# Page sums of a two-layer decoder trunk: four tokens added on VectorE ahead of a quarter-width TensorE sum

## The chip, the cores and the metric

The kernel runs as one program on one core of a Trainium2 chip. The metric is the device time of one execution in microseconds (us). A measurement is a set of such executions, and its median is compared.

## What is computed

One inference step of a two-layer trunk over 520 rows: 512 prompt positions and 8 samples of one token each. The model width is 2048, everything is fp32. The even layer is one wide projection and two mixers, the odd layer is attention with a compressed, a selected and a windowed branch. The part that the change touches is the input of the compressed branch: every sample has 2048 past tokens in 16 pages of 128 tokens (a row of a page is 512 key and 512 value numbers), and the branch wants the mean over each 64-token block.

```
def even_layer(x, pool_prefix, pos, norm_g, w_in, v_gain, w_s, b_s, w_pool, pool_scale, w_out):
    h = rmsnorm(x, norm_g)
    u, v, z_a, p, z_b = split_cols(h @ w_in, EVEN_SPLITS)
    v = rmsnorm(v.reshape(b, t, A_HEADS, A_HEAD_DIM), v_gain...)
    a = gmlp_mix(u, v, w_s[:, :l, :l], b_s[:, :l]) * jax.nn.silu(z_a)
    m = pool_mix(p, pool_prefix, pos, w_pool, pool_scale) * jax.nn.silu(z_b)
    y = x + (jnp.concatenate([a, m], axis=-1) @ w_out).astype(x.dtype)
...
    full_cmp = jnp.concatenate([past(pool_cmp), kv_cmp], axis=1)     # past(pool) = pool[page_table]
    means = blocks(kv_cmp).astype(jnp.float32).mean(axis=2)          # blocks of CMP_BLOCK = 64 tokens
```

## The kernel before

A **weight tile** is 128 output columns of a projection. TensorE multiplies it with all 520 rows of activations in two halves `b` of 260 rows, each over 16 slices `k` of the contraction. To keep fp32 accuracy, weights and activations are split into a rounded high part and the remainder, and each slice takes three products (`main`, L370), so a half is 48 matmuls. Tiles of the program are numbered: the projection into the even layer is tiles 0 to 39, in 4 groups `i` of 10 tiles `c` in the order v, u, za, v, u, za, p, p, zb, zb (`EV`); the projection out of it is tiles 40 to 55; the odd layer follows.

Each tile passes through four engines. SyncE (SP) issues the load of its weights into one of two buffers `RAW` (`load_w`). ScalarE copies them, rounded, to `WH` (`split_hi`, L352) as soon as TensorE is through with the tile that used that buffer, which is the tile before last. VectorE subtracts the remainder into `WL` (`split_lo`, L357). TensorE then runs `main`. ScalarE empties the two result banks (`evac_act`, L383 and L385, or L1302 to L1305), and starts `split_hi` of the next tile right behind. So while TensorE multiplies tile c, ScalarE and VectorE split tile c+1. Every engine takes its instructions in program order; what stands in this order on VectorE in one tile is `split_lo` of the next tile and then the work of the even layer (`norm_v`, `add_bias`, `gate_a`, `pool_chain`, `gate_m`), which follows the end of a tile.

The **page sums** ride along in these 40 tiles. In each of the first 8 tiles of a group SP loads four pages, one of each of four sets (`page_units`), each as 128 tokens on the 128 partitions, 512 columns of keys (`kv` 0) and 512 of values (`kv` 1). TensorE sums them with a 0/1 matrix scaled by 1/64 (`page_blocks`), four fp32 matmuls of 512 columns for each `kv`, one in each group of 32 output columns of the array (`page_sums`, L823). The burst for `kv` 0 stands in the middle of the first half of the tile's matmuls (behind slice 11), that for `kv` 1 in the second half. At the end of a group ScalarE copies the sums out and writes them to memory with one transfer for each `kv` (`stage_means`). The loops over the groups are loops of the program on SP, ScalarE and VectorE, and written out on TensorE.

Behind tile 39 the two last results of the pool mixer are gated on VectorE (`gate_m`), and only then ScalarE and VectorE split the 16 slices of activations for tile 40 (`split_act_act`, `split_act_dve`), slice by slice, with TensorE following in the first half of the tile.

Of the kernel before, what the change touches and what calls it, by code (L numbers as in the profile page):

```python
# [19 lines left out]
F32 = mybir.dt.float32  # L20
F32R = mybir.dt.float32r
BF16 = mybir.dt.bfloat16
I32 = mybir.dt.int32
ALU = mybir.AluOpType
# [35 lines left out]
def _lay_consts():  # L60
# [31 lines left out]
    bm = np.zeros((P, 46))  # L92
    bm[p, 14 + p // 64] = 1.0 / 64
# [28 lines left out]
def build(nc, I, O, xT_scr, x1_scr, szT_scr, means_scr, qT_scr, kT_scr):  # L122
    ctx = ExitStack()
    with ctx:
# [66 lines left out]
        DI8, o = at("diag8", o, [P, NS])  # L191
        PGT, o = at("cmp_pages", o, [P, 2, 4, 512])
        BM, o = at("page_blocks", o, [P, 46])
# [166 lines left out]
        def main(pe, n, half, between=None, split=None):  # L360
# [3 lines left out]
            for b in range(2):  # L364
                wait(pe, evac[b], n + 1)
                for k in range(KT):
                    if split is not None and b == 0:
                        pe.wait_ge(sem("lo_done"), KT * split + k + 1)
                    for q, (w_, x_) in enumerate(((WH, HH), (WH, HL), (WL, HH))):
                        ins = nc.tensor.matmul(MP[:, b, 0:HALF], w_[:, slot, k, :], x_[:, k, b * HALF:(b + 1) * HALF],  # L370
                                               start=(k == 0 and q == 0), stop=(k == KT - 1 and q == 2))
# [108 lines left out]
        def _(sp):  # L480
# [14 lines left out]
            def page_units(i, c):  # L495

                pages = [page_at(nc.sync, "cache_cmp_kv", 32 * i + 8 * s4 + c) for s4 in range(4)]
                for kv in range(2):
                    wait(sp, sem("pages_used"), 16 * i + 2 * c + kv + 1)
                    for s4 in range(4):  # L500
                        nc.sync.dma_start(PGT[:, kv, s4], pages[s4][:, kv * 512:(kv + 1) * 512]).then_inc(
                            sem(f"pages_landed{kv}"), 16)

            sp.wait_ge(sem("table_landed"), 16)
            with sp.Fori(0, PG) as i:
                for c, (kind, e) in enumerate(EV):
                    n, half = tile_no(N_EVEN_IN, 10, i, c)
                    col = nc.sync.snap(EV_COL[kind] + (2 * i + e) * P, min_val=0, max_val=4992)
                    load_w(sp, n, half, w_even[:, :, bass.ds(col, P)])
                    if c >= 2:  # L510
                        page_units(i, c - 2)
# [53 lines left out]
            for kv in range(2):  # L565
                sp.wait_ge(sem(f"means_out{kv}"), 16 * PG + 16)
# [154 lines left out]
        def _(pe):  # L721
# [95 lines left out]
            def page_sums(i, c, kv):  # L817

                wait(pe, sem(f"pages_landed{kv}"), 64 * (8 * i + c) + 64)
                if c == 0:  # L820
                    wait(pe, sem(f"means_staged{kv}"), i + 1)
                for s4 in range(4):
                    ins = nc.tensor.matmul(Y[32 * s4:32 * s4 + 32, kv, :], BM[:, 14 - 2 * c:46 - 2 * c],  # L823
# [1490 lines left out]
```

## Time and profile before

| | before |
|---|---|
| median of 3 runs | 2226.86 us (2226.35 to 2229.04) |
| the profiled execution: its time, and its span in the trace | 2225.52 us, 2223.9 us |
| TensorE matmuls busy | 2124.3 us (96%) |
| VectorE busy, ScalarE busy, GpSimd busy | 824.4 us, 738.2 us, 402.8 us |
| granted TensorE clock, mean | 0.978 |
| bytes moved by DMA, mean rate | 369.88 MB, 166 GB/s |

The span is the stretch from the first to the last instruction of the trace; the time is 1.6 us more. "Busy" is the time in which an engine had an instruction of its own running. Matmuls are pipelined, so their durations overlap and the number of one does not say how far apart they start. The granted clock is the share of full speed that TensorE was given; 1.0 is 2.4 GHz, 0.5 is 1.2 GHz.

### The profile page before, as it was taken

What the parts mean: (1) busy time and instruction counts of PE and PEld (TensorE: products, weight loads), DVE (VectorE), ACT (ScalarE), POOL (GpSimd) and SP (SyncE); (2) the same over time, 40 slices, a digit from 0 to 9 for tenths busy, and PEclk for the clock granted to TensorE, in tenths of its full rate; (3) what the DMA queues carried; (4) which work ended last, traced back from release to release, by engine and by line L of the source; (5) the groups of instructions that cost most, each with busy time, mean ns of one, the idle gap of its engine ahead of it and who ended that gap; (6) DMA issues with size and microseconds to landing.
All of it is one profiled execution on the core that took longest, in us unless ns stands there. A gap on an engine that the chain in (4) does not pass through costs nothing.

```text
span 2223.9 us, 47460 instructions
## 1 busy us (share of the span) xinstructions
PE 2124.3 (96%) x17752; PEld 1885.1 (85%) x17752; DVE 824.4 (37%) x1230; ACT 738.2 (33%) x1211; POOL 402.8 (18%) x570
## 2 busy tenths in 40 slices
PE   3799999999999997999999999999999989999999
PEld 2689889898889996999999999988877755558999
DVE  4524233242243335322333332333333356775221
ACT  3322112222131223222222233455554445564221
POOL 2010101101000000542343555011222110000000
PEclk7799999999999997999999999999999999999999
DMA  7565766657724453555543335678888641113442
GB/s 242 176 204 156 238 199 196 203 164 232 221 80 140 142 178 108 153 152 174 159 148 96 112 102 161 209 254 290 277 278 296 220 126 48 48 29 103 121 137 81
DMA packets 374978, 369.88 MB, mean 166 GB/s; under 512 B 17793, under 2 KB 289354, under 8 KB 374034
## 3 DMA queue, kind: packets, MB, share of 16 engines
q1 hardware_dynamic: 338562, 287.25, 43.0%
q0 software_dynamic: 20640, 63.51, 8.6%
q10 hardware_dynamic: 15616, 16.98, 2.2%
q8 instruction: 101, 1.65, 0.3%
q14 instruction: 59, 0.48, 0.1%
HBM read 335.67 MB, written 49.21 MB: 173 GB/s over the span
## 4 chain that ended last, share of the span: by engine, by line
PE 86%; DVE 5%; DMA 3%; issue 2%; SPq 1%; ACT 1%; POOLq 0%; ACTq 0%; POOL 0%; DVEq 0%
PE main L370 57%; PE main L933 7%; PE acc L823 3%; PE aux L1141 3%; PE aux L1014 3%; PE main L1184 2%; PE aux L1027 2%; PE acc L1209 2%; PE acc L1076 1%; DMA v_ring<-cache_sel_kv 1%; PE aux L873 1%; PE acc L1058 1%; DVE act_lo L681 1%; DVE a_max L2023 1%; SPq L558 1%
## 5 line engine op out<-in xcount | busy, mean ns | idle before, releaser
L370 PE MATMUL main<-act_hi,w_hi 128*128 128x260 f32 x3584 | 1036.5, 289 | 32.6 <-DVE act_lo L681 17.1
L370 PE MATMUL main<-act_hi,w_lo 128*128 128x260 f32 x3584 | 1017.3, 284 | 0.0
L370 PE MATMUL main<-act_lo,w_hi 128*128 128x260 f32 x3584 | 1017.2, 284 | 0.0
L370 PEld LDWEIGHTS main<-act_hi,w_hi 128*128 128x128 f32 x3584 | 679.6, 190 | 98.6 <-issue 70.9
L370 PEld LDWEIGHTS main<-act_lo,w_hi 128*128 128x128 f32 x3584 | 680.9, 190 | 0.2
L370 PEld LDWEIGHTS main<-act_hi,w_lo 128*128 128x128 f32 x3584 | 680.7, 190 | 0.0
L357 DVE TENSOR_TENSOR w_lo<-w_raw,w_hi 128x2048 fp32r<-128x2048 f32 x128 | 295.6, 2310 | 287.6 <-ACT w_hi L352 283.0
L352 ACT CAST w_hi<-w_raw 128x2048 fp32r<-128x2048 f32 x128 | 243.9, 1906 | 53.4 <-issue 24.9
L933 PE MATMUL main<-act_hi,w_hi 128*128 128x260 f32 x512 | 163.4, 319 | 0.0
L933 PE MATMUL main<-act_hi,w_lo 128*128 128x260 f32 x512 | 146.0, 285 | 0.0
L933 PE MATMUL main<-act_lo,w_hi 128*128 128x260 f32 x512 | 145.7, 285 | 0.0
L1490 ACT COPY sel_k_t<-aux 128x512 f32<-128x512 f32 x160 | 92.0, 584 | 153.4 <-PE aux L1014 149.3
L383 ACT COPY head_t<-main 128x260 f32<-128x260 f32 x80 | 30.1, 376 | 332.4 <-PE main L370 330.2
L933 PEld LDWEIGHTS main<-act_hi,w_hi 128*128 128x128 f32 x512 | 97.2, 190 | 27.1 <-issue 26.9
L2255 POOL DMA_DIRECT2D v_ring<-cache_sel_kv x128 | 68.8, 538 | 280.3 <-PE acc L1076 225.7
L1014 PE MATMUL aux<-ident,k_ring 128*128 128x128 f32 x640 | 97.0, 274 | 1.9 <-DMA k_ring<-cache_sel_kv 1.9
L933 PEld LDWEIGHTS main<-act_lo,w_hi 128*128 128x128 f32 x512 | 97.7, 191 | 0.0
L933 PEld LDWEIGHTS main<-act_hi,w_lo 128*128 128x128 f32 x512 | 97.5, 190 | 0.0
L1752 DVE TENSOR_REDUCE head_ss<-head_sq 128x5 f32<-128x640 f32 x28 | 23.0, 822 | 186.3 <-ACT head_sq L1386 186.3
L1184 PE MATMUL main<-probs_t,v_static 128*128 128x512 f32 (+3 forms) x256 | 89.8, 440 | 1.8 <-ACT probs_t L1538 1.8
L1141 PE MATMUL aux<-k_t,q_cmp 128*128 128x128 f32 (+3 forms) x256 | 90.2, 439 | 0.7 <-ACTq L1517 0.7
L2205 POOL TENSOR_TENSOR head_rows<-head_rows,qk_gain 128x640 f32<-128x640 f32 x28 | 84.5, 3017 | 32.4 <-DVE head_rows L1754 32.4
(286 smaller groups left out, 2093.8 us busy)
## 6 DMA issues: line engine op xcount, KB each, us to landing
cmp_pages<-cache_cmp_kv SPq DMA_DIRECT2D x256, 256.0 KB, 3.8
w_raw<-w_in_odd SPq DMA_DIRECT2D x56, 1024.0 KB, 5.6
w_raw<-w_in_even SPq DMA_DIRECT2D x40, 1024.0 KB, 5.7
k_ring<-cache_sel_kv SPq DMA_DIRECT2D x128, 256.0 KB, 4.0
v_ring<-cache_sel_kv POOLq DMA_DIRECT2D x128, 256.0 KB, 4.9
w_raw<-w_out_even SPq DMA_DIRECT2D x16, 1024.0 KB, 6.7
win_kv_sample_out<-state_win_kv SPq DMA_DIRECT2D x8, 2044.0 KB, 10.0
w_raw<-w_out_odd SPq DMA_DIRECT2D x15, 1024.0 KB, 7.1
```

Source lines behind the costliest of these rows:

```text
L352: nc.scalar.copy(WH[:, slot], RAW[:, slot]).then_inc(w_hi, 1)
L357: nc.vector.tensor_tensor(WL[:, slot], RAW[:, slot], WH[:, slot].bitcast(F32), ALU.subtract).then_inc(w_split, 1)
L370: ins = nc.tensor.matmul(MP[:, b, 0:HALF], w_[:, slot, k, :], x_[:, k, b * HALF:(b + 1) * HALF], start=(k == 0 and q == 0), stop=(k == KT ...
L823: ins = nc.tensor.matmul(Y[32 * s4:32 * s4 + 32, kv, :], BM[:, 14 - 2 * c:46 - 2 * c], PGT[:, kv, s4, :], start=(c == 0), stop=(c == 7))
L933: ins = nc.tensor.matmul(MP[:, b, 0:HALF], w_[:, n % 2, k, :], x_[:, k, b * HALF:(b + 1) * HALF], start=(k == 0 and r == 0), stop=(k == KT ...
L1014: ins = nc.tensor.transpose(X[:, j % 2, h * P:(h + 1) * P], KR[:, g % 8, h * P:(h + 1) * P], ident[:])
L1027: ins = nc.tensor.matmul(X[32 * g:32 * g + 32, 2 + p % 2, 0:2 * P], QP[:, smp, g, :], SKT[:, (10 * smp + p) % 3, g, :], start=True, stop=True)
L1141: nc.tensor.matmul(X[:, w % 4, 0:(j + 1) * P], QC[:, e, j * P:(j + 1) * P], KTS[:, br, i, 0:(j + 1) * P], start=True, stop=False)
L1184: ins = nc.tensor.matmul(o_[:, m * P:SEQ], VB[:, i % 2, br, m, :], PT_[:, br, m, m * P:SEQ], start=(br == 0 and m == 0), stop=False)
L1490: nc.scalar.copy(SKT[:, g // 2 % 3, :, (j % 2) * P:(j % 2 + 1) * P], X[:, j % 2, :].rearrange("p (g t) -> p g t", g=KV)).then_inc(sem("k_e ...
L2205: pseq2.do(nc.gpsimd.tensor_tensor(kn, kn, GQ[:, gain].unsqueeze(1).to_broadcast([P, 5, P]), ALU.mult))
L2255: nc.gpsimd.dma_start(VR[:, g % 8], page[:, 512:1024]).then_inc(sem(f"v_landed{g // 2 % 4}"), 16)
```

## The change

A page is loaded in another layout: its 128 tokens lie as four neighbouring tokens on each of 32 partitions, and four pages fill the 128 partitions (one transfer for each page, as before). VectorE adds the four tokens of a partition in two instructions for each `kv`: 1024 elements onto 1024, then 512 onto 512 (`add_pages`). TensorE then has a quarter of the rows to sum: four matmuls of 128 columns, each in another group of output columns. The page work moves from the first 8 tiles of a group to tiles 1 to 8, and the bursts stand behind slice 14 of a half. `add_pages` stands on VectorE right behind `split_lo`. The loops over the groups are written out on SP, ScalarE and VectorE too, and the sums go to memory in 7 transfers for each `kv`.

The second part concerns tile 40. The first four slices of its activations are split during tiles 38 and 39 into a buffer of their own (`HF`, in the place of the page buffer), the others no longer wait for the last gate except the very last slice, and TensorE takes tile 40 in groups of four slices, both halves of a group in turn (`main_grouped`).

```
-    bm[p, 14 + p // 64] = 1.0 / 64
+    bm[p, 8 + p // 16] = 1.0 / 64
...
+        def main_grouped(pe, n, half, split):
+            wait(pe, w_split, n + 3)
+            for k0 in range(0, KT, FIRST):
+                for b in range(2):
+                    if k0 == 0:
+                        wait(pe, evac[b], n + 1)
+                    for k in range(k0, k0 + FIRST):
+                        if b == 0:
+                            pe.wait_ge(sem("lo_done"), KT * split + k + 1)
+                        for q, (w_, x_) in enumerate(operands(slot, k, True)):
+                            ins = nc.tensor.matmul(MP[:, b, 0:HALF], w_, x_[:, b * HALF:(b + 1) * HALF],
...
+                    for r in range(4):
+                        src = pages[r][:, kv * 512:(kv + 1) * 512].rearrange("(p j) c -> p j c", j=4)
+                        nc.sync.dma_start(PGT[32 * r:32 * r + 32, kv], src).then_inc(sem(f"pages_landed{kv}"), 16)
...
-                for s4 in range(4):
-                    ins = nc.tensor.matmul(Y[32 * s4:32 * s4 + 32, kv, :], BM[:, 14 - 2 * c:46 - 2 * c],
-                                           PGT[:, kv, s4, :], start=(c == 0), stop=(c == 7))
+                pe.wait_ge(sem(f"pages_added{kv}"), 2 * (8 * i + u) + 2)
+                for q in range(4):
+                    at_ = 32 * ((group + q) % 4)
+                    ins = nc.tensor.matmul(Y[at_:at_ + 32, kv, q * P:(q + 1) * P], BM[:, 8 - 8 * low:40 - 8 * low],
+                                           PGT[:, kv, 0, q * P:(q + 1) * P], start=(low == 0), stop=(low == 1))
...
-                        if c < 8 and step in (11, 27):
-                            page_sums(i, c, step // KT)
+                        if 1 <= c <= 8 and step in (14, 30):
+                            page_sums(i, c - 1, step // KT)
...
+                for q in range(4):
+                    nc.scalar.dma_start(means_scr[i, 0:P - 32 * q, cols], dst[32 * q:P, q * P:(q + 1) * P]).then_inc(
...
+                        if i == PG - 1:
+                            for k in range(FIRST):
+                                nc.scalar.copy(HF[:, k, 0], A[:, k, :]).then_inc(sem("hi_done"), 1)
...
+            def add_pages(i, c, kv):
+                g = 8 * i + c - 1
+                dve.wait_ge(sem(f"pages_landed{kv}"), 64 * g + 64)
+                nc.vector.tensor_tensor(PGT[:, kv, 0:2], PGT[:, kv, 0:2], PGT[:, kv, 2:4], ALU.add).then_inc(
+                    sem(f"pages_added{kv}"), 1)
+                dve.wait_ge(sem(f"pages_added{kv}"), 2 * g + 1)
+                nc.vector.tensor_tensor(PGT[:, kv, 0], PGT[:, kv, 0], PGT[:, kv, 1], ALU.add).then_inc(
...
                     split_lo(dve, nn, nhalf)
+                    add_pages(i, c, 0)
+                    add_pages(i, c, 1)
                     if kind == "u":
                         norm_v(i, e)
```

VectorE's queue in a tile u and the tile za behind it, before: the last rows of a u tile (`norm_v`), then `split_lo` and the bias of the za tile. `w_lo`, `w_hi`, `w_raw` are the split weights, `aux` a result bank.

```order
L1634 TENSOR_REDUCE v_sumsq<-chain_75 128x5 [waits v_sq]
L324 ISA [waits v_rstd,s_ready]
L1639 TENSOR_TENSOR v_norm<-aux,v_rstd 128x640 [waits gv_out]
L324 REGISTER_ALU
L357 TENSOR_TENSOR w_lo<-w_raw,w_hi 128x2048 [waits w_hi]
L324 REGISTER_ALU
L1646 ISA [waits s_ready]
L1646 TENSOR_TENSOR act<-aux,b_spatial 128x512
```

The same place of the changed kernel:

```order
L1675 TENSOR_REDUCE v_sumsq<-chain_75 128x5 [waits v_sq]
L1680 TENSOR_TENSOR v_norm<-aux,v_rstd 128x640 [waits gv_out,s_ready,v_rstd]
L360 TENSOR_TENSOR w_lo<-w_raw,w_hi 128x2048 [waits w_hi]
L1752 TENSOR_TENSOR cmp_pages<-cmp_pages 128x1024 [waits pages_landed0]
L1755 TENSOR_TENSOR cmp_pages<-cmp_pages 128x512 [waits pages_added0]
L1752 TENSOR_TENSOR cmp_pages<-cmp_pages 128x1024 [waits pages_landed1]
L1755 TENSOR_TENSOR cmp_pages<-cmp_pages 128x512 [waits pages_added1]
L1687 TENSOR_TENSOR act<-aux,b_spatial 128x512 [waits s_ready]
```

Four additions now stand between the subtraction for the next tile and the tile's own bias.

TensorE's queue around the first burst of a tile, before (`acc` is the bank of the page sums) and of the changed kernel:

```order
L370 MATMUL main<-act_hi,w_lo 128x260
L823 MATMUL acc<-cmp_pages,page_blocks 32x512 [waits pages_landed0]
L823 MATMUL acc<-cmp_pages,page_blocks 32x512 x3
L370 MATMUL main<-act_hi,w_hi 128x260
L370 MATMUL main<-act_lo,w_hi 128x260
```

```order
L395 MATMUL main<-act_hi,w_lo 128x260
L853 MATMUL acc<-cmp_pages,page_blocks 32x128 [waits means_staged0,pages_added0]
L853 MATMUL acc<-cmp_pages,page_blocks 32x128 x3
L395 MATMUL main<-act_hi,w_hi 128x260
L395 MATMUL main<-act_lo,w_hi 128x260
```

The burst waited for a transfer; it now waits for VectorE's second addition, and the rest of the tile's matmuls stand behind it.

## Rows read from the trace of the kernel before

**Rows 1.** The page, part 4: the chain that ended last, by line.
```profile
PE main L370 57%; PE main L933 7%; PE acc L823 3%; PE aux L1141 3%; PE aux L1014 3%; PE main L1184 2%; PE aux L1027 2%; PE acc L1209 2%; PE acc L1076 1%; DMA v_ring<-cache_sel_kv 1%; PE aux L873 1%; PE acc L1058 1%; DVE act_lo L681 1%; DVE a_max L2023 1%; SPq L558 1%
```

**Rows 2.** Groups by line, 0 to 720 us: count, busy us, mean ns, idle before.
```profile
L823 PE MATMUL acc<-cmp_pages,page_blocks 128*32 128x512 f32 x512 | 69.9, 619 | 5.1 <-DMA cmp_pages<-cache_cmp_kv 5.1
```

**Rows 3.** Timeline, PE, one burst: start us, duration us, engine, line, operation.
```profile
133.96 0.28 PE L370 MATMUL main<-act_hi,w_lo 128*128 128x260 f32 x1
134.18 1.06 PE L823 MATMUL acc<-cmp_pages,page_blocks 128*32 128x512 f32 x8
135.17 0.39 PE L370 MATMUL main<-act_hi,w_hi 128*128 128x260 f32 x1
135.39 0.28 PE L370 MATMUL main<-act_lo,w_hi 128*128 128x260 f32 x1
```

**Rows 4.** Groups by line and shape, VectorE, 0 to 720 us.
```profile
L357 DVE TENSOR_TENSOR w_lo<-w_raw,w_hi 128x2048 fp32r<-128x2048 f32 x47 | 107.6, 2289 | 113.9 <-ACT w_hi L352 113.5
L701 DVE TENSOR_TENSOR sq_sum<-sq_sum,sq 128x520 f32<-128x520 f32 x19 | 13.3, 699 | 1.6
```

**Rows 5.** Timeline, VectorE, the last gate and tile 40 (idle time before, releaser).
```profile
647.07 0.70 DVE L1703 TENSOR_TENSOR act<-act,silu_z 128x520 f32 x1 [0.26 <-DVE act L1698]
648.46 9.86 DVE L712 TENSOR_TENSOR act_lo<-act,act_hi 128x520 fp32r<-128x520 f32 x16 [0.69 <-ACT act_hi L707]
...
664.78 0.43 DVE L1737 TENSOR_TENSOR act<-main,residual 128x260 f32<-128x260 f32 x1 [3.93 <-PE main L370]
```

**Rows 6.** Timeline, VectorE, subtractions during tiles 11, 12, 13, 17 and 18.
```profile
238.35 2.29 DVE L357 TENSOR_TENSOR w_lo<-w_raw,w_hi 128x2048 fp32r<-128x2048 f32 x1 [12.66 <-ACT w_hi L352]
255.29 2.28 DVE L357 TENSOR_TENSOR w_lo<-w_raw,w_hi 128x2048 fp32r<-128x2048 f32 x1
268.29 2.28 DVE L357 TENSOR_TENSOR w_lo<-w_raw,w_hi 128x2048 fp32r<-128x2048 f32 x1
...
329.41 2.29 DVE L357 TENSOR_TENSOR w_lo<-w_raw,w_hi 128x2048 fp32r<-128x2048 f32 x1
343.26 2.29 DVE L357 TENSOR_TENSOR w_lo<-w_raw,w_hi 128x2048 fp32r<-128x2048 f32 x1
```

**Rows 7.** Timeline, PE, first bursts (`kv` 0) of tiles 11, 12, 13 and 17.
```profile
240.06 1.07 PE L823 MATMUL acc<-cmp_pages,page_blocks 128*32 128x512 f32 x8
254.50 1.07 PE L823 MATMUL acc<-cmp_pages,page_blocks 128*32 128x512 f32 x8
269.49 1.06 PE L823 MATMUL acc<-cmp_pages,page_blocks 128*32 128x512 f32 x8
326.63 1.06 PE L823 MATMUL acc<-cmp_pages,page_blocks 128*32 128x512 f32 x8
```

**Rows 8.** Timeline, ScalarE, emptying the first half of tiles 11 and 18.
```profile
242.91 0.38 ACT L383 COPY u_t<-main 128x260 f32<-128x260 f32 x1 [4.70 <-PE main L370]
...
342.37 0.39 ACT L385 ACTIVATE silu_z<-main 128x260 f32<-128x260 f32 x1 [3.38 <-PE main L370]
```

**Rows 9.** Timeline, PE, tile 1.
```profile
95.81 1.94 PE L823 MATMUL acc<-cmp_pages,page_blocks 128*32 128x512 f32 x8 [4.23 <-DMA cmp_pages<-cache_cmp_kv]
97.68 0.58 PE L370 MATMUL main<-act_hi,w_hi 128*128 128x260 f32 x1
```

**Rows 10.** Stretches of tile 1: length, busy of each engine, granted clock (PEclk), DMA share.
```profile
93.00:94.00 1.00, 0.00 (x0) 0.00 (x0) 0.00 (x0) 0.00 (x0) 0.00 (x0) 0.75 0.96 295
...
99.00:100.00 1.00, 1.00 (x6) 1.00 (x6) 0.00 (x0) 0.00 (x0) 0.00 (x0) 0.50 1.20 294
100.00:101.00 1.00, 1.00 (x9) 1.00 (x9) 0.00 (x0) 0.31 (x1) 0.00 (x0) 0.84 1.13 326
```

**Rows 11.** Timeline, PE, the last pool product ahead of tile 40.
```profile
643.87 1.91 PE L813 MATMUL aux<-pool_diff,w_pool_group 128*128 128x260 f32 x8
```

**Rows 12.** Timeline, ScalarE's queue, the transfer of the value sums behind tile 38.
```profile
633.56 0.34 ACTq L1313 DMA_DIRECT2D means_scr<-v_t  x1
```

**Rows 13.** Timeline, VectorE, the subtraction of tile 40's weights.
```profile
636.33 2.29 DVE L357 TENSOR_TENSOR w_lo<-w_raw,w_hi 128x2048 fp32r<-128x2048 f32 x1 [1.82 <-ACT w_hi L352]
```

More of the change, by code:

```diff
@@ L358, in split_lo, with operands, main @@
                                     ALU.subtract).then_inc(w_split, 1)
-        def main(pe, n, half, between=None, split=None):
+        def operands(slot, k, first):
+            hi, lo = (HF[:, k, 0], HF[:, k, 1]) if first and k < FIRST else (HH[:, k], HL[:, k])
+            return (WH[:, slot, k], hi), (WH[:, slot, k], lo), (WL[:, slot, k], hi)
+        def main_grouped(pe, n, half, split):
+            slot = half[1]
+            wait(pe, w_split, n + 3)
[8 more added lines that the diff above has]
+                            ins = nc.tensor.matmul(MP[:, b, 0:HALF], w_, x_[:, b * HALF:(b + 1) * HALF],
+                                                   start=(k == 0 and q == 0), stop=(k == KT - 1 and q == 2))
+                    if k == KT - 1:
+                        ins.then_inc(mm_done, 1)
+        def main(pe, n, half, between=None, split=None, first=False):
             slot = half[1]
@@ L852, in out_even @@
                     if first and c == 0:
+                        main_grouped(pe, n, half, 1)
                         pe.wait_ge(sem("y_used"), 9)
-                        main(pe, n, half, None, 1)
                     else:
-                        main(pe, n, half)
+                        main(pe, n, half, first=True)
             out_even(0, True)
@@ L1327, in copy_tail @@
                 nc.scalar.copy(TLS[:], X[0:NS, 1, 0:P]).then_inc(sem("tail_copied"), 1)
-            with act.Fori(0, PG) as i:
+            for i in range(PG):
                 for c, (kind, e) in enumerate(EV):
@@ L1336, in _ @@
                         if e == 0:
[L1337 removed]
+                            wait(act, sem("means_out1"), 112 * i + 16)
                         evac_act(act, n, VT)
@@ L1703, in gate_m @@
                 nc.vector.tensor_tensor(a, a, SZ[:], ALU.mult).then_inc(sem("z_used"), 1)
+            def add_pages(i, c, kv):
+                if not 1 <= c <= 8:
+                    return
+                g = 8 * i + c - 1
[4 more added lines that the diff above has]
+                nc.vector.tensor_tensor(PGT[:, kv, 0], PGT[:, kv, 0], PGT[:, kv, 1], ALU.add).then_inc(
+                    sem(f"pages_added{kv}"), 1)
             dve.wait_ge(sem("xT_out"), 16)
-            with dve.Fori(0, PG) as i:
+            for i in range(PG):
                 seq.loop(i, 2 + 14, 0)
```

74 lines of the change are left out of this document (45 added, 29 removed).

## The prediction, made before the changed kernel ran

> **What bounds the kernel now.** I read the chain that ended last first. It is TensorE nearly all the way: `main` alone is 57% of it, the page sums 3% [rows 1]. So in the 40 tiles of the projection into the even layer a microsecond that TensorE saves or waits is a microsecond of the time; anything on another engine counts only where TensorE waits for it. Then the groups by line: 512 rows of page-sum matmuls, eight to a burst, are 64 bursts, with 5.1 us of idle time ahead of all of them [rows 2]. Then the timeline around one burst: ordinary matmuls start 0.12 us apart, but from the last one ahead of the burst (133.96) to the second behind it (135.39) it is 1.43 us where two steps would be 0.24 [rows 3]. A burst costs 1.19 us of TensorE, and 64 cost 76 us. That is all the first part of the change can win from.
>
> **The burst.** The fp32 product of 512 columns becomes one of 128. Of the 1.19 us, 0.99 lie between the burst's start and the next matmul [rows 3], and only they can shrink with the columns: by three quarters (0.74 us), if nothing in them is fixed. With eight loads and matmuls still to issue I take 0.6 us, and 0.3 as the low end, since the trace shows no such burst of 128 columns. 64 x 0.6 = 38.4 us gained, between 19 and 47.
>
> **The additions, and who waits for them.** No row shows these additions, but two instructions of the same kind and precision stand to either side: 520 elements take 0.699 us, 2048 take 2.289 [rows 4]. On that line 1024 take 1.22 and 512 take 0.69. The second waits for the first; two dependent steps of a gate leave 0.26 us between them, a loop's register step included [rows 5], and written out I take 0.15. So a `kv` is added 1.22 + 0.15 + 0.69 = 2.06 us after VectorE starts on it, and with TensorE's release 2.1. Four instructions for each tile are some 4 us, or 130 us over 32 tiles, on an engine that is idle most of that time. The share of busy time says that this is free. The order says otherwise.
>
> The additions stand behind `split_lo` of the next tile. That subtraction cannot begin before ScalarE has filled the buffer, and ScalarE cannot begin before the tile ahead of the current one is through. So `split_lo` always runs inside the current tile, and the page sums of the same tile now stand behind it. The question is whether `split_lo` plus 2.1 us ends before TensorE has done 15 slices of its first half. I compare the two in one group (tiles 10 to 19), taking where the first burst stands now, plus 1.08 us for nine more matmuls at 0.12 us.
>
> Tile 11 (a u tile, behind a v tile): `split_lo` ends at 238.35 + 2.29 = 240.64 [rows 6], sums ready at 242.74. TensorE is there at 240.06 + 1.08 = 241.14 [rows 7]. It waits 1.6 us. Tile 12 (za, behind u): `split_lo` itself is late, because `norm_v` stands ahead of it and waits for the end of the u tile, a square and GpSimd. It ends at 257.57, ready at 259.67, wanted at 255.58: 4.1 us. Tile 13 (behind za, with the gate ahead): 272.67 against 270.57, 2.1 us. Tiles 14, 15 and 16 repeat these three to within 0.1 us. Tile 17 (the second p) has the whole pool chain ahead of `split_lo`: ready at 331.70 + 2.1 = 333.80, wanted at 327.71, 6.1 us. Tile 18 has no burst before, so I place it by the emptying of its first half. In tile 11 that begins 2.85 us behind the burst's start [rows 7, 8], of which 1.19 is the burst; so tile 18 would be through 15 slices at 342.37 - 1.66 + 1.08 = 341.79 [rows 8]. Its sums are ready at 343.26 + 2.29 + 2.1 = 347.65 [rows 6]: 5.9 us.
>
> A group waits 2 x (1.6 + 4.1 + 2.1) + 6.1 + 5.9 = 27.6 us, four groups 110 us. The wait does not heal itself: everything in the next tile is again timed from the end of this one. The sums for `kv` 1 are ready 2 us after those for `kv` 0, while TensorE wants them half a tile later (48 matmuls, 5.7 us): no wait. Queued behind the waiting burst is the rest of the tile; queued behind the additions on VectorE are `add_bias`, `norm_v` and the like, which wait for the tile's end anyway. The pages for `kv` 0 are asked for when the burst of the tile before has freed the buffer, more than 6 us before they are wanted, so they should have landed. If VectorE's small steps run tighter without the loop, the long waits shrink by some tenths; if the additions take 2.7 us, as much as a whole subtraction and a gap, each wait grows by 0.6. That gives 100 to 130 us.
>
> **The clock.** Waits of 4 to 6 us have a second price. The trace holds one: in tile 1 TensorE stood 4.23 us waiting for pages [rows 9]. Within that idle stretch the granted clock fell from 1.0 to 0.5 (2.4 to 1.2 GHz), and it came back only at about 100.3, 4.5 us after work had resumed at 95.81 [rows 9, 10]; the burst took 1.87 us to the next matmul there, against 0.99 [rows 9, 3]. Half of 4.5 us is 2.2 lost; with some falls coming later I take 2.0, between nothing and 2.2. Four waits in each group (tiles 12, 15, 17, 18) are as long: 16 x 2.0 = 32 us. For the eight waits of 2.1 us no row decides it; at 2.0 each they would cost at most 16 us more, and I take none.
> The Trainium skill (TensorE: Matmul & The Clock Gate, Part 1 and the closing table) says the same from its side: an idle TensorE is throttled to half rate, sustained work releases it, and idle gaps between bursts of matmuls are to be kept short. By that rule a change that trades busy time for gaps pays twice, and the long waits are the ones that fall, so the sum would be the same; the trace agrees in its gap of 4.23 us.
>
> **The start.** The 4.23 us of tile 1, and the 2 us of its slow clock, were a wait for pages asked for late in their own tile. The first pages are now wanted a tile later: 6.2 us gained, or nothing if they are late again.
>
> **Tile 40.** Before, TensorE ended the last pool product at 643.87 + 1.91 = 645.8 [rows 11], stood until the last gate and the first split slice were through, and then followed VectorE, whose 16 subtractions take 9.86 us, 0.62 each [rows 5]. The tile's second half is added to the residual at 664.78 [rows 5], so TensorE ended at about 664.4. Now four slices lie ready, 24 matmuls or 2.9 us of work. VectorE begins with slice 4 after the gate, at 647.8, and has it at 648.5, about when TensorE arrives at 648.7; slices 4 to 7 then pace TensorE for 0.7 us, and behind that it lags the subtractions. It ends at 645.8 + 96 x 0.12 + 0.7 = 658.0: 6.4 us gained.
>
> **What rides along at no cost.** The sums leave in 14 transfers in place of 2. At 0.34 us of ScalarE's queue each [rows 12] that is 4.1 us more ahead of `split_hi` of the tile after next, and in the last group four copies of slices more, at some 0.6 us. The cover is tile 39: `split_lo` of tile 40 ended at 638.62 [rows 13] and would end at about 645, and TensorE wants it at 645.8. If an issue took 0.5 us, TensorE would wait 1 to 2 us at each of four places: 6 us at most, taken as nothing. The written-out loops remove register steps from engines that are not waited for, except as counted above.
>
> **The sum.** The profiled execution took 2225.5 us (0.1% under the median of 2226.9). 2225.5 + 110 + 32 - 38.4 - 6.2 - 6.4 = 2316.5, so 2316 us, 4% slower.
>
> **Rivals.** *The clock holds.* The waits come, but each idle stretch is too short beside the work around it. For it: 64 bursts with small gaps never lowered the clock after tile 1. Against: the one gap of the same length did. Time: 2284 us. *More falls.* The eight waits of 2.1 us lower the clock too: 2332, and with the burst's low end 2351. *The waits hardly come, and the kernel is faster.* The gains add to 51 us, so without falls the waits would have to stay under 12.7 us a group, not 27.6. Additions that cost nothing would still leave 2 x 2.0 + 4.0 + 3.8 = 11.8 us for the late `split_lo` alone, so the additions would have to take some 0.1 us, where 520 elements alone take 0.7 [rows 4]; or `split_lo` would have to end 1.9 us earlier at all eight places, though it can only follow a cast that waits for the end of a tile. With no waits at all it would be 2174 us.
>
> **How the numbers follow.** Waits with falls at the long ones: 0.62, 2298 to 2331. Clock holds, or falls at few: 0.18, 2275 to 2298. More falls or dearer additions: 0.15, 2331 to 2365. Waits mostly absent: 0.05, of which 0.04 faster and 0.01 no change. The range of 2278 to 2338 leaves out the fast case and the ends of the dear and the cheap one. A measurement of this kernel tells about 0.2% (4.5 us) from no change. Faster 0.04, same 0.01, slower 0.95.
>
> **What would show it.** TensorE idle ahead of the first burst of a tile, released by VectorE's second addition, 32 times: about 1.6, 4.1, 2.1, 1.6, 4.1, 2.1, 6.1 and 5.9 us in a group, and no such idle time at the second bursts. A granted clock of 0.5 in stretches behind the waits of 4 to 6 us. Additions of 1.22 and 0.69 us. A burst of about 0.6 us. Tile 40 with no idle time ahead of it, and 6 us shorter. The prediction is wrong if the additions end before slice 15, or if the clock holds.

## The result, and the profile after

The changed kernel takes 2298.5 us (median of 4 runs, 2292.9 to 2299.8), against 2226.6 us in the runs of before beside it: a ratio of 1.032, interval 1.0295 to 1.0351. It is 3.2% slower; forecast were 2316 us and a range of 2278 to 2338. The profiled execution took 2299.1 us, with a span of 2297.6.

The chain that ended last, by line, now holds VectorE's additions (`cmp_pages`) and the subtraction ahead of them; `main` fell from 57% to 49% [rows 1]:

```profile
PE main L395 49%; PE main L963 7%; DVE w_lo L360 3%; PE aux L1171 2%; PE aux L1044 2%; PE main L1214 2%; DVE cmp_pages L1752 2%; DMA v_ring<-cache_sel_kv 2%; PE acc L1239 2%; PE aux L1057 1%; PE acc L853 1%; PE acc L1106 1%; PE aux L903 1%; DVE cmp_pages L1755 1%; DVE chain L1718 1%
```

The waits of TensorE by releaser (us in total, times, longest): the page sums wait for the second addition, L1755, 32 times, where before they waited 5.1 us for pages [rows 2].

```profile
PE acc L853 <- DVE cmp_pages L1755: 85.5, 32, 4.4
```

The timeline of TensorE has these waits one by one. First tile 1, then the first bursts of tiles 11 to 18, the group that the prediction worked through (start, duration, and in brackets the idle time ahead):

```profile
95.83 0.43 PE L853 MATMUL acc<-cmp_pages,page_blocks 128*32 128x128 f32 x8 [1.19 <-DVE cmp_pages L1755]
257.60 0.43 PE L853 MATMUL acc<-cmp_pages,page_blocks 128*32 128x128 f32 x8 [1.26 <-DVE cmp_pages L1755]
275.16 0.66 PE L853 MATMUL acc<-cmp_pages,page_blocks 128*32 128x128 f32 x8 [4.38 <-DVE cmp_pages L1755]
292.11 0.43 PE L853 MATMUL acc<-cmp_pages,page_blocks 128*32 128x128 f32 x8 [1.02 <-DVE cmp_pages L1755]
305.83 0.43 PE L853 MATMUL acc<-cmp_pages,page_blocks 128*32 128x128 f32 x8 [1.06 <-DVE cmp_pages L1755]
323.37 0.65 PE L853 MATMUL acc<-cmp_pages,page_blocks 128*32 128x128 f32 x8 [4.31 <-DVE cmp_pages L1755]
340.14 0.43 PE L853 MATMUL acc<-cmp_pages,page_blocks 128*32 128x128 f32 x8 [1.02 <-DVE cmp_pages L1755]
357.13 0.66 PE L853 MATMUL acc<-cmp_pages,page_blocks 128*32 128x128 f32 x8 [4.33 <-DVE cmp_pages L1755]
376.28 0.66 PE L853 MATMUL acc<-cmp_pages,page_blocks 128*32 128x128 f32 x8 [4.11 <-DVE cmp_pages L1755]
```

Eight waits, all at first bursts, four of them long: the forecast pattern, but 21.5 us in this group and not 27.6. The four behind long waits take 0.66 us where the others take 0.43. That is the clock. Stretches of 2 us around the wait that ended at 275.16 (length, busy time of PE, PEld, DVE, ACT and POOL, granted clock, DMA share, GB/s):

```profile
272.00:274.00 2.00, 0.00 (x0) 0.00 (x0) 2.00 (x1) 0.00 (x0) 1.30 (x2) 0.81 0.60 154
274.00:276.00 2.00, 0.84 (x9) 0.46 (x10) 1.97 (x3) 0.00 (x0) 0.62 (x1) 0.50 1.16 300
276.00:278.00 2.00, 2.00 (x10) 2.00 (x11) 0.94 (x2) 0.39 (x1) 0.00 (x0) 0.50 0.81 198
278.00:280.00 2.00, 2.00 (x11) 2.00 (x10) 0.00 (x0) 0.00 (x0) 0.00 (x0) 0.50 0.95 237
280.00:282.00 2.00, 2.00 (x19) 2.00 (x18) 0.00 (x0) 0.00 (x0) 0.00 (x0) 0.99 1.02 210
```

It falls inside the idle stretch and is back some 5 us after work resumed, as in tile 1 before [rows 10]. Tile 1 itself lost its wait of 4.23 us [rows 9] and stands 1.19.

The burst, where nothing is waited for: from the last ordinary matmul ahead of it (263.65) to the second behind it (264.45) it is 0.80 us, where two steps are 0.24. It costs 0.56 us, against 1.19 [rows 3].

```profile
263.65 0.28 PE L395 MATMUL main<-act_hi,w_lo 128*128 128x260 f32 x1
263.87 0.43 PE L853 MATMUL acc<-cmp_pages,page_blocks 128*32 128x128 f32 x8
264.22 0.39 PE L395 MATMUL main<-act_hi,w_hi 128*128 128x260 f32 x1
264.45 0.28 PE L395 MATMUL main<-act_lo,w_hi 128*128 128x260 f32 x1
```

Tile 40, first TensorE (the last pool product and the first matmul of the tile), then VectorE (the twelve subtractions behind the gate, the residual add of the second half):

```profile
720.55 1.91 PE L841 MATMUL aux<-pool_diff,w_pool_group 128*128 128x260 f32 x8
723.15 0.51 PE L380 MATMUL main<-act_first,w_hi 128*128 128x260 f32 x2 [0.69 <-DVE w_lo L360]
...
724.42 7.41 DVE L1784 TENSOR_TENSOR act_lo<-act,act_hi 128x520 fp32r<-128x520 f32 x12
...
734.95 0.43 DVE L1800 TENSOR_TENSOR act<-main,residual 128x260 f32<-128x260 f32 x1 [0.58 <-PE main L380]
```

From the end of the pool product to the second residual add it is 734.95 - 722.46 = 12.5 us, against 19.0 before [rows 5, 11].

### The profile page after: what moved, and what is told of

Same layout as the page of the kernel before. It is cut to its first block, busy times and chain, and to the rows that moved or that the text cites. A ratio compares the mean times of both kernels' runs of the same rounds, so it can differ in the third digit from the quotient of the medians.

```text
span 2297.6 us, 46459 instructions
## 1 busy us (share of the span) xinstructions
PE 2119.6 (92%) x17752; PEld 1918.7 (84%) x17752; DVE 949.1 (41%) x1358; ACT 726.8 (32%) x1204; POOL 403.7 (18%) x570
## 4 chain that ended last, share of the span: by engine, by line
PE 75%; DVE 14%; DMA 3%; issue 3%; ACT 1%; SPq 1%; POOL 1%; POOLq 1%; ACTq 0%; DVEq 0%
PE main L395 49%; PE main L963 7%; DVE w_lo L360 3%; PE aux L1171 2%; PE aux L1044 2%; PE main L1214 2%; DVE cmp_pages L1752 2%; DMA v_ring<-cache_sel_kv 2%; PE acc L1239 2%; PE aux L1057 1%; PE acc L853 1%; PE acc L1106 1%; PE aux L903 1%; DVE cmp_pages L1755 1%; DVE chain L1718 1%
## 5 line engine op out<-in xcount | busy, mean ns | idle before, releaser
L395 PE MATMUL main<-act_hi,w_hi 128*128 128x260 f32 x3432 | 1008.1, 294 | 29.1 <-DVE act_lo L709 17.1
L395 PE MATMUL main<-act_lo,w_hi 128*128 128x260 f32 x3432 | 988.3, 288 | 0.0
L395 PE MATMUL main<-act_hi,w_lo 128*128 128x260 f32 x3432 | 987.1, 288 | 0.0
L395 PEld LDWEIGHTS main<-act_hi,w_hi 128*128 128x128 f32 x3432 | 665.9, 194 | 54.3 <-issue 28.7
L395 PEld LDWEIGHTS main<-act_lo,w_hi 128*128 128x128 f32 x3432 | 666.9, 194 | 0.2
L395 PEld LDWEIGHTS main<-act_hi,w_lo 128*128 128x128 f32 x3432 | 666.3, 194 | 0.0
L963 PE MATMUL main<-act_hi,w_hi 128*128 128x260 f32 x512 | 163.6, 319 | 0.0
L963 PE MATMUL main<-act_hi,w_lo 128*128 128x260 f32 x512 | 145.9, 285 | 0.0
L963 PE MATMUL main<-act_lo,w_hi 128*128 128x260 f32 x512 | 145.7, 285 | 0.0
L963 PEld LDWEIGHTS main<-act_hi,w_hi 128*128 128x128 f32 x512 | 97.3, 190 | 27.0 <-issue 26.8
L853 PE MATMUL acc<-cmp_pages,page_blocks 128*32 128x128 f32 x512 | 30.6, 315 | 85.5 <-DVE cmp_pages L1755 85.5
L963 PEld LDWEIGHTS main<-act_lo,w_hi 128*128 128x128 f32 x512 | 97.8, 191 | 0.0
L1955 DVE TENSOR_TENSOR scores<-aux,sel_bias 128x256 f32<-128x256 f32 x64 | 27.2, 425 | 170.5 <-PE aux L1057 170.5
L963 PEld LDWEIGHTS main<-act_hi,w_lo 128*128 128x128 f32 x512 | 97.5, 191 | 0.0
```

Of the source, the lines that this page charges most:

```text
L395: ins = nc.tensor.matmul(MP[:, b, 0:HALF], w_, x_[:, b * HALF:(b + 1) * HALF], start=(k == 0 and q == 0), stop=(k == KT - 1 and q == 2))
L853: ins = nc.tensor.matmul(Y[at_:at_ + 32, kv, q * P:(q + 1) * P], BM[:, 8 - 8 * low:40 - 8 * low], PGT[:, kv, 0, q * P:(q + 1) * P], start= ...
L963: ins = nc.tensor.matmul(MP[:, b, 0:HALF], w_[:, n % 2, k, :], x_[:, k, b * HALF:(b + 1) * HALF], start=(k == 0 and r == 0), stop=(k == KT ...
```

## The experiments

Changes are against the changed kernel unless another base is named. Times are medians; the ratio is to the kernel before, run on the same chip. "Clock lost" is my sum, over stretches of 2 us from 88 to 740 us (tile 1 to the end of tile 39 at least), of 2 us times one minus the granted clock: 5.1 us before, 46.1 in the changed kernel, whose part within the idle time itself costs nothing.

**Without the additions.**

```
-                    add_pages(i, c, 0)
-                    add_pages(i, c, 1)
...
-                pe.wait_ge(sem(f"pages_added{kv}"), 2 * (8 * i + u) + 2)
+                pe.wait_ge(sem(f"pages_landed{kv}"), 64 * (8 * i + u) + 64)
```

> VectorE's additions are left out and TensorE sums the first of the four tokens of every page as soon as the page has landed (so the page means lack three of every four tokens). Theory (the loss is TensorE waiting for the additions at the first burst, and the clock falling behind the long ones): the 85.5 us of waits go, and about 35 us of half clock with them: 2298.5 - 87 - 35 = about 2176 us, clearly under the kernel before. Rival (the burst in four column groups, the transfers of a page by quarters or something else in the tiles costs time of its own): only the waits go, 2298.5 - 87 = about 2211 us, and the granted clock stays at 0.958.

2208.7 us, ratio 0.992 (0.9907 to 0.9941). Faster than before, but 33 us over the 2176 of my theory, and the trace names the rest. With the additions gone the same bursts wait for the pages themselves:

```profile
PE acc L853 <- DMA cmp_pages<-cache_cmp_kv: 23.2, 17, 3.9
```

23.2 us of it, and 8.5 us of clock lost. So the additions are the cause of the loss, and behind them lay a second limit that their lateness had hidden. The rival's 2211 us is close by its number only: the clock is back at 0.975, not 0.958.

**Where the bursts stand.** Three kernels that move nothing but the bursts. Steps count the slices through both halves of a tile, 0 to 15 and 16 to 31, so slice 14 of each half is steps 14 and 30:

```
-                        if 1 <= c <= 8 and step in (14, 30):
-                            page_sums(i, c - 1, step // KT)
+                        if 1 <= c <= 8 and step in (28, 31):
+                            page_sums(i, c - 1, (28, 31).index(step))
```

> The bursts stand behind steps 28 and 31 of a tile, not 14 and 30. A step is three matmuls of 0.118 us, so the first burst is asked for 14 x 0.354 = 5.0 us later than in the changed kernel, more than its longest wait of 4.38 us. Theory (the additions come late, nothing else is wrong): the waits at the first bursts go, the second additions, about 1.9 us behind the first ones, are just ready at step 31 or up to 1 us late: 2175 to 2195 us, faster than the kernel before. Rival 1 (the page buffer comes free later, the next pages land later, and the waits move to the second bursts): 2215 to 2298 us with waits at the second bursts. Rival 2 (the clock does not fall because of the waits): about 2211 us.

2208.8 us, ratio 0.992 (0.9900 to 0.9946): as fast as without any additions. 28.3 us of waits are left, up to 2.8 us, and 8.5 us of clock lost; VectorE now waits 99.5 us for pages, in 45 places. So the time lies between my theory and its first rival: the waits at the first bursts went, and the 28 us of others are all at second bursts, where the first rival put them, at a smaller price than it gave. They hang on the pages: the transfers of pages hold 6% of the chain that ended last, where the changed kernel's chain does not list them.

> The bursts stand behind steps 20 and 30. The first burst is asked for 6 x 0.354 = 2.1 us later. Theory: the waits of 1.0 to 1.3 us go, those of 4.1 to 4.4 us shrink to 2.0 to 2.3 us (16 of them, 34 us in place of 85.5), and behind waits that short the clock stays up, as it stayed up behind the waits of 1 us: 2298.5 - 52 - 35 = about 2211 us. Rival (the clock falls behind a wait of 2 us too): 2298.5 - 52 = about 2246 us.

2225.6 us, ratio 1.000 (0.9992 to 1.0017). The 16 long waits shrank to 1.94 to 2.25 us, as the theory had it; 39.5 us are left in all. The clock fell behind 8 of the 16 and held behind the others, with 13.6 us of clock lost, so the time lies between the two sides and neither was right about the clock.

> The bursts stand behind steps 24 and 30, so that the two halves of the page buffer come free 6 steps apart, where steps 28 and 31 freed them nearly together and VectorE then waited 99.5 us for pages in 45 places. The first burst is asked for 10 x 0.354 = 3.5 us later than in the changed kernel, so that of its waits of 4.1 to 4.4 us some 0.6 to 0.9 stay (16 of them, about 12 us) and those of 1 us go. Theory (two limits meet: the additions behind the split, and the landing of the next pages, 5 to 6 us behind their issue): about 2200 to 2206 us, a little under the 2208.8 of steps 28 and 31. Rival (only lateness counts): 10 us or more above 2208.8, as steps 20 and 30 were 17 us above it.

2205.6 us, ratio 0.991 (0.9898 to 0.9926): the lowest of all and faster than both kernels of the study, within the theory's 2200 to 2206; the rival by which only lateness counts is out. From steps 28 and 31 (0.992, 0.9900 to 0.9946) it is not clear of noise. No wait is over 1.74 us, and the clock does not fall once (0.0 lost):

```profile
PE acc L853 <- DVE cmp_pages L1755: 26.3, 34, 1.7
```

85.5 - 26.3 = 59 us of waits less, and 32 us of falls (below): 2298.5 - 91 = 2207.

**The additions ahead of the split.**

```
+                    add_pages(i, c, 0)
                     split_lo(dve, nn, nhalf)
-                    add_pages(i, c, 0)
                     add_pages(i, c, 1)
```

> The additions of the first half of a page's columns stand ahead of the split of the next weight tile on VectorE, those of the second half behind it as before. Theory (the first burst waits because the 2.28 us split, and what VectorE still had to do before it, stand ahead of the additions): the first additions end about 2.3 us earlier, the waits of 1 us go and the long ones shrink to about 2.0 us: about 2211 us if the clock holds behind 2 us, about 2246 us if it does not. Rival (the pages have not landed so early, VectorE waits for them and the split is pushed back): waits of 3 us and more stay, 2270 us or more, perhaps with TensorE waiting for the low part of the weights at a tile's start.

2252.3 us, ratio 1.012 (1.0100 to 1.0137). 46 us of the loss come back, so the order counts; but 55.2 us of waits stay, up to 3.0 us, with 25.6 us of clock lost. VectorE waits 106.2 us for pages in 48 places, 12.9 us in 9 in the changed kernel: the pages are not there so early. That is the rival's mechanism, at a smaller price than it gave; TensorE did not wait for the low part of the weights.

**The clock by itself.**

```
+                        if c in (2, 5, 7, 8) and step == 14:
+                            wait(pe, evac[1], n + 1)
+                            for _ in range(34):
+                                nc.tensor.matmul(MP[:, 1, 0:HALF], WH[:, half[1], 0], HH[:, 0, 0:HALF],
+                                                 start=True, stop=True)
```

> In the four tiles of a group whose first burst waits 4.1 to 4.4 us (tiles 2, 5, 7 and 8 of its ten), 34 matmuls of 260 columns whose result nothing uses stand ahead of that burst, into the half of the main accumulator that is not in use: 34 x 0.118 = 4.0 us of work that fills the wait. Theory (the half clock behind a long wait is caused by TensorE standing idle): the waits shrink to below 0.5 us, their time is still spent, the clock stays at full speed and only the 16 falls go: 2298.5 - 35 = about 2263 us. Rival (the clock falls for another reason, or what stands behind the waits is late work and not the clock): no change, about 2298 us, or more by what of the 4.0 us does not fit into the waits.

2266.4 us, ratio 1.018 (1.0165 to 1.0199); forecast 2263. TensorE does 4 us of useless work in each long wait, the sums come no earlier, and the kernel is 32 us faster. In the tile shown above a wait of 0.34 us is left of 4.38 (timeline, TensorE), and the stretches around it keep the full clock (columns as above):

```profile
266.93 0.42 PE L853 MATMUL acc<-cmp_pages,page_blocks 128*32 128x128 f32 x8 [0.34 <-DVE cmp_pages L1760]
```

```profile
266.00:268.00 2.00, 1.66 (x19) 1.25 (x19) 1.97 (x3) 0.00 (x0) 0.40 (x1) 1.00 1.17 323
268.00:270.00 2.00, 2.00 (x19) 2.00 (x18) 0.70 (x2) 0.39 (x1) 0.00 (x0) 1.00 0.73 196
```

So 16 falls cost 32 us, 2.0 each on average, and they come from TensorE's idle time.

**GpSimd's multiplication.** In tiles 2 and 5 of a group the first addition took 2.56 us in place of 1.22, with GpSimd multiplying beside it. Timeline of the changed kernel in tile 12, VectorE and then GpSimd:

```profile
269.63 2.28 DVE L360 TENSOR_TENSOR w_lo<-w_raw,w_hi 128x2048 fp32r<-128x2048 f32 x1
271.83 2.56 DVE L1752 TENSOR_TENSOR cmp_pages<-cmp_pages 128x1024 f32<-128x1024 f32 x1
274.42 0.69 DVE L1755 TENSOR_TENSOR cmp_pages<-cmp_pages 128x512 f32<-128x512 f32 x1
...
269.98 3.32 POOL L2217 TENSOR_TENSOR v_norm<-v_norm,v_gain 128x640 f32<-128x640 f32 x1 [1.12 <-DVE v_norm L1680]
```

```
-                    vg = VG[:, bass.ds((2 * i + e) * P, P)].unsqueeze(1).to_broadcast([P, 5, P])
-                    nc.gpsimd.tensor_tensor(VN[:], VN[:], vg, ALU.mult).then_inc(sem("v_ready"), 1)
+                    vg = VG[:, bass.ds((2 * i + e) * P, P)].unsqueeze(1).to_broadcast([P, 1, P])
+                    nc.gpsimd.tensor_tensor(VN[:, 4:5], VN[:, 4:5], vg, ALU.mult).then_inc(sem("v_ready"), 1)
```

> GpSimd multiplies only one of the five row blocks of the normed v by its gain (the other four stay without it). Theory (the first addition takes 2.56 us in place of 1.22 in tiles 2 and 5 of a group because that multiplication runs on GpSimd at the same time): it takes 1.22 us in these 8 tiles too, their waits shrink from 4.3 to about 3.0 us, 8 x 1.34 = 10.7 us, so about 2288 us, and about 2270 us if the clock then holds there. Rival (the addition is slow there for another reason, such as pages being written by transfers): 2298 us, additions of 2.56 us as before.

2289.0 us, ratio 1.029 (1.0266 to 1.0304), 9.5 us less than the changed kernel; forecast 10.7. The addition takes 1.48 us there:

```profile
266.90 1.48 DVE L1752 TENSOR_TENSOR cmp_pages<-cmp_pages 128x1024 f32<-128x1024 f32 x1
```

The excess falls from 1.34 to 0.26 us with a fifth of GpSimd's elements (1.34 / 5 = 0.27). The waits in these tiles shrink by 1.1 us, to 3.2 or 3.3. The clock still fell in them (44.3 us lost, against 46.1 before the edit).

**The parts of the change alone.** Two kernels on the base of the kernel before. First only the written-out loops (`with dve.Fori(0, PG) as i:` to `for i in range(PG):`, and so on ScalarE and SP), then these and the part for tile 40 (`HF`, `main_grouped` and the order of the splits as in the diff above), with the page sums of before:

> The kernel before with the loops of SP, ScalarE and VectorE over the four groups written out and nothing else. Theory (writing them out makes VectorE's short steps follow each other more closely, but TensorE waits for none of them in the kernel before): within 3 us of 2226.6, with the pool chain on VectorE near 5.1 us in place of 6.1. Rival (the written-out code is itself slower or faster for the kernel): more than 5 us off, and the pool chain unchanged would mean that the additions, not the loops, changed it.

> The kernel before with only this part of the change: the first four blocks of the activations are split into a buffer of their own at the end of the last group and tile 40 goes through its two halves four blocks at a time (with the loops of SP, ScalarE and VectorE over the four groups written out); the page sums are those of before. Theory (this part is worth the 6.3 us that the span from the last pool product to the first residual add of tile 40 lost): 2226.6 - 6.3 = about 2220 us. Rival (the gain came from the page part, which moves the first four splits' cover): within 2 us of the kernel before.

Loops alone: 2222.2 us, ratio 0.9989 (0.9979 to 0.9999). The runs of before beside it had 2224.5; most of the 2.3 us lies in the waits for pages, 1.9 us here where before it was 5.1 [rows 2]. The pool chain of tile 17 begins at 334.12 and `split_lo` behind it at 339.14, 5.02 us, as in the changed kernel (367.06 to 372.08), where before the two were 5.93 apart (337.33 to 343.26, the last [rows 6]). With tile 40: 2215.3 us, ratio 0.996 (0.9947 to 0.9976), 6.9 us under the loops alone; the prediction had 6.4.

**The page layout alone**, on the kernel before:

```
-                        nc.sync.dma_start(PGT[:, kv, s4], pages[s4][:, kv * 512:(kv + 1) * 512]).then_inc(
+                        src = pages[s4][:, kv * 512:(kv + 1) * 512].rearrange("(p j) c -> p j c", j=4)
+                        nc.sync.dma_start(PGT[32 * s4:32 * s4 + 32, kv], src).then_inc(
```

> The kernel before, but each page is loaded in the layout of the change: four neighbouring tokens on each of 32 partitions, where before its 128 tokens lay on 128 partitions (the sums then mix tokens of other blocks; the work is the same). Theory (the layout makes the transfers of pages slower: 0.56 us to issue one and 5.1 us to land where before it was 0.33 and 3.8): it shows here too, with everything else as before, while TensorE, which wants its pages half a tile after they were asked for, still does not wait: 0.5 us or more to issue, 4.5 us or more to land, and a time within 5 us of 2225. Rival (they are slower only because of where the change asks for them, beside the load of the weights): 0.33 us and 3.8 us as before.

2249.1 us, ratio 1.013 (1.0093 to 1.0157): with nothing on VectorE changed the kernel is 24 us slower. In the profiled execution, the fastest of the four, whose span is 18.7 us longer than before, TensorE waits for pages 23.7 us in 17 times where before it was 5.1 in 2 [rows 2], which is all of the 18.7 (the others took up to 2260.3 us, the two longest at a granted clock of 0.971 and 0.973 against 0.979 in this one):

```profile
L824 PE MATMUL acc<-cmp_pages,page_blocks 128*32 128x512 f32 x512 | 69.9, 619 | 23.8 <-DMA cmp_pages<-cache_cmp_kv 23.7
```

The page transfers. The time of an issue on SP's queue (min, median and max in ns), of the kernel before and then of this one:

```profile
L501 SPq DMA_DIRECT2D cmp_pages<-cache_cmp_kv x256: 332/333/1449, 65.8 to 605.2; - x128
```

```profile
L502 SPq DMA_DIRECT2D cmp_pages<-cache_cmp_kv x256: 563/564/4062, 67.6 to 625.2; - x128
```

And the page's lines of DMA issues (KB each, median us from issue to landing), in the same order:

```profile
cmp_pages<-cache_cmp_kv SPq DMA_DIRECT2D x256, 256.0 KB, 3.8
```

```profile
cmp_pages<-cache_cmp_kv SPq DMA_DIRECT2D x256, 256.0 KB, 6.1
```

The same bytes to 32 partitions instead of 128 take 1.7 times as long to issue and 1.6 times as long to land. The theory was right about both, and wrong that TensorE would not notice. This is likely the second limit that the kernel without additions met, whose pages landed after 6.7 us; that kernel was not timed with the old layout.
The Trainium skill (SBUF — State Buffer, Door 1: The DMA port swizzle) has a rule for this: the rate of a transfer depends on how many of the 16 memory ports its partitions reach, and by its table 32 neighbouring partitions reach 8. The runs agree with the direction; a placement of one page over all 16 ports was not tried.

**One transfer a page**, to see whether the issues or the landing hold the late bursts back. The buffer holds both halves of a row side by side, so that a page is one run of 16 KB on each partition. The first kernel has bursts at (25, 31), the second at (28, 31).

```
-                for kv in range(2):
-                    sp.wait_ge(sem("pages_used"), 2 * unit + kv + 1)
-                    for r in range(4):
+                sp.wait_ge(sem("pages_used"), 2 * unit + 2)
+                for r in range(4):
+                    src = pages[r].rearrange("(p j) c -> p (j c)", j=4)
+                    dst = PGT[32 * r:32 * r + 32].rearrange("p j k c -> p (j k c)")
```

> A page is loaded by one transfer of all its columns, 16 KB to each of 32 partitions, in place of two of half the columns (so 4 transfers a tile, not 8), issued when both halves of the buffer are free; the bursts stand behind steps 25 and 31. Theory (what is left in the kernels with late bursts is VectorE waiting for pages, because 8 issues of 0.56 to 0.73 us run one after the other on SP's queue): the issues of a tile take 2 to 3 us in place of 5.9, the last page lands 3 us earlier, the 28 us of waits at the bursts fall under 10 us: about 2185 to 2195 us, the fastest so far. Rival (the landing is bound by the bytes or by the 32 partitions of a page, not by the issues): landing of 10 us and more for the double transfer, waits as with steps 28 and 31 or longer, 2205 us or more.

> As the kernel with one transfer a page, with the bursts behind steps 28 and 31, those of the kernel that gave 2208.8 us with two transfers a page: the same places, only the transfers differ. Theory (the issues on SP's queue are what is late): VectorE's 99.5 us of waits for pages shrink to less than half, TensorE's 28 us to less than 10, about 2185 to 2195 us. Rival (bytes or partitions bind): no gain, 2205 to 2215 us.

2387.0 us, ratio 1.072 (1.0706 to 1.0742), and 2326.9 us, ratio 1.046 (1.0439 to 1.0472): both far slower than with two transfers a page, and the theory falls. The second kernel, the same two views:

```profile
L528 SPq DMA_DIRECT2D cmp_pages<-cache_cmp_kv x128: 315/316/1412, 34.1 to 727.0; - x128
```

```profile
cmp_pages<-cache_cmp_kv SPq DMA_DIRECT2D x128, 512.0 KB, 8.8
```

The issues did shrink, to four of 0.32 us a tile, though each still goes to 32 partitions, so the 32 partitions alone do not make an issue long. But a page of 512 KB lands 8.8 us after its issue, and nothing can be asked for before the second burst, which ends the tile. VectorE waits 206.6 us for pages in 31 places, and TensorE 105.2 us for the sums. The edit changes the size of a transfer and the moment of the first half's request together; how much each cost was not separated.

## Why the prediction was right, step by step

**The mechanism.** Both main terms are shown. The additions come late (taking them out, or asking for them later, turns the loss into a gain), and the clock falls behind the long waits because TensorE idles in them (filling them with useless work gives 32 us back). The rival by which the clock holds is out. So is the one by which the waits hardly come.

**The waits: 110 us forecast, 85.5 found.** This is the term that was mis-sized. By tile: 1.6, 4.1, 2.1, 1.6, 4.1, 2.1, 6.1, 5.9 against 1.26, 4.38, 1.02, 1.06, 4.31, 1.02, 4.33, 4.11. Three errors run against each other. First, I let VectorE's chains keep their old length, up to "some tenths". Written out, they let `split_lo` end earlier by up to 1.5 us, and the loops alone did the same. From the first matmul of a tile to the end of `split_lo` in it (us):

| tile | 11 | 12 | 13 | 17 | 18 |
|---|---|---|---|---|---|
| before | 5.00 | 7.57 | 5.56 | 9.47 | 9.33 |
| loops alone | 4.70 | 6.77 | 4.74 | 7.97 | 7.85 |
| changed | 4.70 | 6.76 | 4.75 | 7.97 | 7.84 |

The rows of tile 18, before (its `split_lo` is the last of [rows 6]), with the loops alone, and changed:

```profile
336.22 0.37 PE L370 MATMUL main<-act_hi,w_hi 128*128 128x260 f32 x1
```

```profile
333.58 0.37 PE L370 MATMUL main<-act_hi,w_hi 128*128 128x260 f32 x1
339.14 2.29 DVE L357 TENSOR_TENSOR w_lo<-w_raw,w_hi 128x2048 fp32r<-128x2048 f32 x1
```

```profile
366.52 0.37 PE L395 MATMUL main<-act_hi,w_hi 128*128 128x260 f32 x1
372.08 2.28 DVE L360 TENSOR_TENSOR w_lo<-w_raw,w_hi 128x2048 fp32r<-128x2048 f32 x1
```

Second, the sums were ready 1.86 us behind the split (tile 18: 374.36 to 376.22), not 2.1; between the two additions stand 0.03 us (271.83 + 2.56 to 274.42), not 0.15. Against both, the first addition in the za tiles took 2.56 us, where I had priced it without GpSimd beside it; without that, tiles 12 and 15 would have waited about 3.0 us. Over the group, 27.6 - 6.8 - 1.9 + 2.7 = 21.6, and 21.5 were found, so these three account for the group.

**The clock: 32 us forecast, 32 found**, 2.0 us a fall on average, as read from the single fall of before. The eight waits that I had at 2.1 us came at 1.02, and the clock held there; what waits of 2.1 us would have cost here was not put to the test.

**The burst: 38.4 us forecast, 64 x (1.19 - 0.56) = 40.3 found.** Three quarters of the columns gone save half of the burst.

**The start and tile 40.** Tile 1 lost its long wait. Tile 40 gained 6.5 us in the span of the changed kernel and 6.9 alone. The 14 transfers did show: an issue took some 0.45 us (median; 0.34 to 0.83), and TensorE stood 0.69 us for tile 40's weights, within the 0 to 6 us allowed.

**The sum again, with what was found:** 2225.5 + 85.5 + 32 - 40.3 - 6.2 - 6.5 = 2290, against 2299.1 (the 6.2 of the start is kept as forecast). Of the 9 us that stay, 1.2 lie at the start (the first main matmul at 63.25 us, not 62.05), some 2 in idle time that is counted only from a matmul's modelled end (0.06 us ahead of each of 32 bursts), and about 3.5 come behind 1450 us in the odd layer, where the change has no part; the last few are not accounted for.

**What I passed over.** I wrote that the pages "should have landed", and for the changed kernel that held: no burst waits for a page. VectorE does, 12.9 us in all, but each time ahead of its additions for `kv` 1, for which TensorE does not wait. But I took the new layout to cost nothing. It costs 24 us in the kernel before. The kernel without additions stopped at 2209 us because of 23 us of waits for pages; in those with late bursts VectorE starts its additions late because it waits for pages, 43 to 100 us in all, so the layout's share is likely there too, but no run takes it out of them.

## What to carry to other kernels

Work that is given from a busy engine to an idle one is paid for where it stands in the idle engine's order: ask when the result will be ready there and when it is wanted, not how busy the engine is, and move the point of use (here from step 14 to step 24 of a tile's 32) before giving the idea up. Where the waiting engine's clock falls when it idles, price a wait of several microseconds at about one and a half times its length: 4.3 us cost 6.3 here. A layout that makes the sum cheap can make the load dear, and a wait elsewhere can hide it, so time a new layout alone.

## What the hardware showed unexpectedly

**VectorE and GpSimd took turns.** GpSimd's multiplication runs from 269.98 to 273.30. The split beside its first 1.93 us keeps its 2.28 us; the addition, beside which it ran another 1.39 us past the split's end, took 1.34 us longer. It looks as if GpSimd stood still during the split and VectorE's addition during the rest of the multiplication. The run with a fifth of the elements agrees: the multiplication still took 2.24 us, of which 1.93 lie beside the split (264.70 to 266.98) and 0.31 behind it, and the addition took 0.26 us longer.

```profile
265.05 2.24 POOL L2217 TENSOR_TENSOR v_norm<-v_norm,v_gain 128x128 f32<-128x128 f32 x1 [1.13 <-DVE v_norm L1680]
```

The Trainium skill (GPSIMD Engine Reference, 1. Specifications) says that GpSimd's access to the on-chip memory is shared with VectorE and contended by VectorE instructions with two inputs there; both instructions here have two, and only the second was slowed, so the rule alone does not say who waits.

**The layout of a load.** 256 KB to 32 partitions, four rows to each, took 0.56 us to issue and 6.1 us to land where 128 partitions took 0.33 and 3.8; in the changed kernel, with the pages asked for at other times, it was 5.1 to land. With one run of 16 KB to each of 32 partitions the issue took 0.32 us again, for twice the bytes, so the long issue does not come with the 32 partitions alone.

**The clock near 2 us.** It held behind every wait of up to 1.74 us in the kernel with bursts at 24 and 30, and with bursts at 20 and 30 it fell behind 8 of 16 waits of 1.94 to 2.25 us. The length of a wait alone does not decide it. In the kernel without additions the clock fell behind a wait of 1.64 us, with the page layout alone it held behind one of 2.99 (timeline, TensorE, then a stretch behind the wait, columns as above):

```profile
163.06 0.43 PE L853 MATMUL acc<-cmp_pages,page_blocks 128*32 128x128 f32 x8 [1.64 <-DMA cmp_pages<-cache_cmp_kv]
164.00:166.00 2.00, 2.00 (x13) 2.00 (x12) 0.00 (x0) 0.38 (x1) 0.00 (x0) 0.61 1.17 285
```

```profile
232.71 1.07 PE L824 MATMUL acc<-cmp_pages,page_blocks 128*32 128x512 f32 x8 [2.99 <-DMA cmp_pages<-cache_cmp_kv]
234.00:236.00 2.00, 2.00 (x19) 2.00 (x19) 0.00 (x0) 0.38 (x1) 0.00 (x0) 1.00 1.04 216
```

The waits of 4.1 to 4.4 us in the changed kernel all brought a fall. What decides between the shorter ones stays open.
